# Summing up 80 modulation tiles on GpSimd instead of VectorE, in a two-block transformer kernel

## The chip, the core and the metric

The kernel runs on one core of one Trainium2 chip. The metric is the device time of one execution in microseconds (us), as the median of several runs. TensorE does matmuls, VectorE (DVE in the profile) and ScalarE (ACT) elementwise work, GpSimd (POOL) some elementwise work too, and SyncE (SP) issues all the transfers from the chip's memory.

## The reference

One sequence of 512 positions with 1024 features passes through three layers: one with sliding-window attention, one with stick-breaking attention, and one with a gated convolution and a state-space scan. The first two are modulated: a vector of 6 x 1024 numbers for each of them is computed from the condition `c`, and shifts, scales and gates the layer.

```python
cond = jax.nn.silu(c)
for i in range(DEPTH):                               # DEPTH = 2
    mod = (cond @ ada_w[i] + ada_b[i])[:, None, :]   # 1024 by 6144
    sh1, sc1, g1, sh2, sc2, g2 = jnp.split(mod, 6, axis=-1)
    h = rmsnorm(x, norm1_g[i]) * (1.0 + sc1) + sh1
    y = attention(h)        # sliding window if i == 0, stick-breaking if i == 1
    x = x + g1 * y
    h = rmsnorm(x, norm2_g[i]) * (1.0 + sc2) + sh2
    x = x + g2 * swiglu(h, w_gate[i], w_up[i], w_down[i])
```

The change concerns `cond @ ada_w[i]` alone: 2 x 6 products of a vector of 1024 with a 1024 x 1024 matrix.

## The kernel before

**The order of the work.** A list of ticks is written out once, by `score()`. Each of the five engines runs through the whole list in that order and does its own part of each tick, if it has one. So the ticks' order is every engine's program order, and engines meet only at semaphores. `woven(main, side, every)` puts one step of a side job after each `every` steps of a main one.

**The matrix work.** The weights come as 361 units of 128 x 1024 (`stream`), eight blocks of 128 x 128 each. SP loads a unit into one of three `raw` tiles (L1738), ScalarE rounds it to `whi` (L1005), and VectorE forms the rest, `wlo` (L1274). Each block is then three matmuls on TensorE (L710, L713, L714). The tick `cut(u + 3)` stands where unit u has been used up; at it ScalarE and VectorE cut unit u + 3, and SP loads unit u + 6, after VectorE's cut of unit u + 3.

**The modulation.** Its 12 pieces (j = 0 to 11) come in the order of `MODS`, each in nine steps: eight ticks `fma` (n = 8 j + k, one 128 x 1024 tile of `ada_w` each), then one `modsum`. At `fma(n)` VectorE multiplies tile n by the k-th column of `cond` and adds it into the one accumulator `modacc` (L1294 for k = 0, which only multiplies; L1297 for the seven others, one scalar_tensor_tensor each). At `modsum(j)` TensorE adds up `modacc` over the partitions with matmuls of one column (L755), and VectorE adds the bias (L1304). The next piece may write `modacc` only when TensorE has read it. In TensorE's program the matmuls of `modsum(j)` stand between those of the layer, so TensorE stops there if the eight tiles aren't in yet.

Tiles 0 to 15 are loaded at the start into room of their own (`early`). Tiles 16 to 95 pass through a ring of three: SP issues the load of tile n + 2 at the tick `fma(n)`, and waits first, in its own queue, until tile n - 1 has been used (L1750, L1751). The loads of the weight units stand in the same queue.

**Where the ticks stand.** Pieces 0 and 1 come first. Then one step follows after each of the 32 (head pair, block of rows) steps of the sliding-window attention: pieces 2, 3 and 4, and five tiles of piece 5. The other three tiles of piece 5 and pieces 6 to 11 are woven into the first feed-forward layer, one step after each six blocks. Thirty of them go into its first part, which has 32 such places; so one piece, the one that ends at `modsum(8)`, has more blocks between its steps than the others.

**GpSimd's work.** At the start it computes the angles of the rotary embedding (L1645 to L1665). During the attention it raises 128 x 8 statistics to a power at each tick `query(t)` (L1679), for which VectorE waits in `scores(t, 0)` before it can do the softmax. From the output projection on it adds up squares for the norms (L1688) and computes their roots (L1674).

Of the kernel before, what the change touches and what calls it, by code (L numbers as in the profile page):

```python
# [12 lines left out]
ALU = mybir.AluOpType  # L13
# [4 lines left out]
KD = D // P  # L18
DFF = 2816
KF = DFF // P  # L20
HALF = 12
# [485 lines left out]
def program(nc, ctx, io, ticks):  # L507
    def signal(name, by=1):
        return Signal(ctx.enter_context(nc.semaphore(name)), by)
# [4 lines left out]
    d_ada = [signal(f"d_ada{i}", 16) for i in range(3)]  # L514
    d_early = [signal(f"d_early{i}", 16) for i in range(16)]
    d_ya = [signal(f"d_ya{i}", 16) for i in range(KD)]
    t_mm, t_mod, t_norm, t_att, t_stick, t_ssd = (signal(f"t_{n}") for n in ("mm", "mod", "norm", "att", "stick", "ssd"))
    a_cut, a_half, a_ev, a_sq, a_att, a_stick, a_ssd = (
        signal(f"a_{n}") for n in ("cut", "half", "ev", "sq", "att", "stick", "ssd"))
    v_cut, v_half, v_ev, v_mod, v_norm, v_res, v_att, v_stick, v_ssd, v_conv = (  # L520
        signal(f"v_{n}") for n in ("cut", "half", "ev", "mod", "norm", "res", "att", "stick", "ssd", "conv"))
    p_sum, p_pow, p_rope, p_ssd = (signal(f"p_{n}") for n in ("sum", "pow", "rope", "ssd"))
    ya_dram = nc.dram_tensor("ya", (KD, P, S), F, kind="Internal").ap()

    place = [-(-nc.sbuf_base // 64) * 64]
# [1 line left out]
    def alloc(name, shape, dt=F, where=None):  # L527
        n = -(-4 * int(np.prod(shape[1:])) // 64) * 64
        h = nc.alloc_sbuf_tensor_at(name, shape, dt, offset=place[0] if where is None else where)
        if where is None:  # L530
            place[0] += n
        return h
# [19 lines left out]
    early = alloc("early", [P, HALF, 1024], where=early_at)  # L552
    early2 = alloc("early2", [P, 4, 1024], where=early_at - 16 * 1024)
# [17 lines left out]
    def cols(n):  # L571
        a = used[0]
        used[0] += n
        assert used[0] <= NCOL
        return small[:, a:a + n]
# [8 lines left out]
    cond = cols(8)  # L584
    mod = {(l, j): cols(8) for l in range(2) for j in range(6)}
# [8 lines left out]
    ada = [slab[:, (23 + 2 * i) * S:(25 + 2 * i) * S] for i in range(4)]  # L594
    modacc = ada[3]
# [90 lines left out]
    def tensor(e):  # L686
        w = Waits(e)
# [61 lines left out]
        def modsum(j):  # L749
            l, jj = MODS[j]  # L750
            b = take(("mod", j))
            w.wait_ge(d_in, "vec")
            w.wait_ge(v_mod, ("fma", 8 * j + 7))
            for d in range(8):
                i = e.matmul(b[:, d:d + 1], modacc[:, quarter(d)], C("one"), start=d == 0, stop=True, skip_group_check=True)  # L755
            i.then_inc(*t_mod.up(j))
            give(("mod", j), v_mod, ("add", j))
# [507 lines left out]
    def vector(e):  # L1265
        w = Waits(e)
# [16 lines left out]
                e.tensor_tensor(acc, acc, sq_of(0, d), ALU.add).then_inc(*v_norm.up(("acc", 0, d)))  # L1283

        def fma(n):
            j, k = divmod(n, KD)
            a = early[:, n, :] if n < HALF else early2[:, n - HALF, :] if n < 16 else ada[(n - 16) % 3]
            if n == 0:
                w.wait_ge(a_att, "cond")
            w.wait_ge(*((d_early[n], "in") if n < 16 else (d_ada[(n - 16) % 3], n)))  # L1290
            if k == 0:
                if j:
                    w.wait_ge(t_mod, j - 1)
                e.tensor_scalar(modacc, a, cond[:, 0:1], None, ALU.mult).then_inc(*v_mod.up(("fma", n)))  # L1294
            else:
                w.wait_ge(v_mod, ("fma", n - 1))
                e.scalar_tensor_tensor(modacc, a, cond[:, k:k + 1], modacc, ALU.mult, ALU.add).then_inc(*v_mod.up(("fma", n)))  # L1297
# [330 lines left out]
    def gpsimd(e):  # L1628
        w = Waits(e)
# [22 lines left out]
        def first():  # L1652
# [4 lines left out]
            reduce_angle(ang, turn, 1.0 / 4096, 0.0)  # L1657
            next_step(e.tensor_copy(ang2, ang))

        def angles():  # L1660
            reduce_angle(ang2, turn, 1.0, 0.25)
            next_step(e.tensor_scalar(ang2, ang2, float(np.pi / 2), None, ALU.add))
            reduce_angle(ang, turn, 1.0, 0.0)
            e.tensor_scalar(ang2, ang2, LIM, -LIM, ALU.min, ALU.max).then_inc(*p_rope.up("cos"))
            e.tensor_scalar(ang, ang, LIM, -LIM, ALU.min, ALU.max).then_inc(*p_rope.up("sin"))  # L1665
# [48 lines left out]
        def decay(g, h):  # L1714
# [3 lines left out]
            e.tensor_tensor(ex[:, P:], ex[:, P:], Ct[g % 2][:, P:], ALU.mult).then_inc(*p_ssd.up(("ex", g, h)))  # L1718

        do = {"first": first, "angles": angles, "tables": tables, "pow": pow_, "kstat": lambda: head_pow("k"), "query": head_pow, "sq": sq,  # L1720
              "evac": evac, "state": state, "decay": decay}
        for name, *a in ticks:
            if name in do:
                do[name](*a)
# [3 lines left out]
    def sync(e):  # L1728
        w = Waits(e)
# [15 lines left out]
        def fma(n):  # L1745
            while loaded[1] < min(96, n + 3):
                q = loaded[1]
                loaded[1] += 1
                if q >= 19:
                    w.wait_ge(v_mod, ("fma", q - 3))  # L1750
                e.dma_start(ada[(q - 16) % 3], ada_in(q)).then_inc(*d_ada[(q - 16) % 3].up(q))  # L1751

        def first():
# [26 lines left out]
        for n in range(16):  # L1780
            a = early[:, n, :] if n < HALF else early2[:, n - HALF, :]
            e.dma_start(a, ada_in(n)).then_inc(*d_early[n].up("in"))
        do = {"cut": lambda u: load(), "fma": fma, "first": first, "evac": evac, "fetch": fetch, "final": final}
        for name, *a in ticks:
            if name in do:
# [3 lines left out]
    engines = tensor, scalar, vector, gpsimd, sync  # L1789
    signals = [d_in, d_pos, d_out, *d_x, *d_raw, *d_ada, *d_early, *d_ya, t_mm, t_mod, t_norm, t_att, t_stick, t_ssd, a_cut, a_half,  # L1790
               a_ev, a_sq, a_att, a_stick, a_ssd, v_cut, v_half, v_ev, v_mod, v_norm, v_res, v_att, v_stick, v_ssd, v_conv, p_sum,
               p_pow, p_rope, p_ssd]
    for engine in engines:
        engine(Dry())
    for s in signals:
# [89 lines left out]
```

## Time and profile before

| | |
|---|---|
| median of 3 runs | 2571.52 us (2566.35 to 2572.07) |
| the profiled execution's own time | 2571.86 us |
| its span in the profile | 2570.0 us |
| TensorE busy (matmul) | 2435.2 us, 95% |
| VectorE busy | 1274.9 us, 50% |
| ScalarE busy | 919.7 us, 36% |
| GpSimd busy | 184.1 us, 7% |
| TensorE's granted clock, mean | 0.967 of full speed |

The shares are means over stages that differ. Matmuls overlap, so a TensorE that is busy all the time need not be at its peak. The granted clock has two levels, 1.2 and 2.4 GHz; a figure between 0.5 and 1 is a mean over both.

### The profile page before, as it was taken

Reading aid. Unit: us, or ns where it says so; the run is one execution under the profiler, and the core shown is the slowest. Engines: PE = TensorE matmul, PEld = TensorE weight load, DVE = VectorE, ACT = ScalarE, POOL = GpSimd, SP = SyncE. Lnnn points to the kernel's source line nnn. Section 1 sums busy time; section 2 is a strip of 40 time slices with the busy share of each in tenths; the row PEclk is TensorE's granted clock in tenths of the full one; section 3 lists DMA queues with packets and bytes.
Section 4 is the critical chain, followed back from the end, with each engine's and each line's share of the span. In section 5 each row is a group of like instructions: output and inputs, shape, how many; then the busy total and the mean of one; then the engine's idle time right before and its main releaser. Section 6 shows DMA issues by size and latency. Waiting matters only on the chain.

```text
span 2570.0 us, 27082 instructions
## 1 busy us (share of the span) xinstructions
PE 2435.2 (95%) x10902; PEld 1902.9 (74%) x10902; DVE 1274.9 (50%) x1954; ACT 919.7 (36%) x1468; POOL 184.1 (7%) x146
## 2 busy tenths in 40 slices
PE   3888899999899999999999999999999999999998
PEld 3655788888766656788887787768668888788886
DVE  6786455543444443433333546567674244554453
ACT  1554322122356663332233224333334322332232
POOL 7200100000100000000001000111211001000001
PEclk9988899999899998999999999999999999899999
DMA  6332255643221111233332232222112333233232
GB/s 237 124 129 100 99 193 183 207 146 98 66 66 42 50 33 41 74 98 99 99 94 95 82 97 92 90 66 66 49 58 85 112 98 99 66 98 107 91 99 74
DMA packets 70973, 250.83 MB, mean 98 GB/s; under 512 B 7872, under 2 KB 8000, under 8 KB 70848
## 3 DMA queue, kind: packets, MB, share of 16 engines
q1 hardware_dynamic: 70848, 249.11, 29.9%
q8 instruction: 86, 1.41, 0.2%
q14 instruction: 39, 0.32, 0.0%
HBM read 244.88 MB, written 4.19 MB: 97 GB/s over the span
## 4 chain that ended last, share of the span: by engine, by line
PE 88%; DVE 6%; ACT 3%; issue 2%; POOL 1%; DMA 0%; SPq 0%; POOLq 0%; DVEq 0%; ACTq 0%
PE pb L710 25%; PE pb L713 24%; PE pb L714 24%; PE pb L896 2%; DVE slab L1297 2%; PE pb L871 2%; PE pb L963 1%; PE pb L883 1%; PE pb L755 1%; PE pb L885 1%; PE pb L967 1%; ACT whi L1005 1%; PE pb L732 1%; PE pb L734 1%; PE pb L733 1%
## 5 line engine op out<-in xcount | busy, mean ns | idle before, releaser
L1274 DVE TENSOR_TENSOR wlo<-raw,whi 128x1024 fp32r<-128x1024 f32 x361 | 448.9, 1245 | 772.4 <-ACT whi L1005 772.1
L710 PE MATMUL pb<-hhi,whi 128*128 128x512 f32 x1976 | 803.1, 406 | 9.4 <-ACT hhi L1033 6.2
L713 PE MATMUL pb<-hlo,whi 128*128 128x512 f32 x1976 | 780.2, 395 | 0.6 <-DVE hlo L1335 0.5
L714 PE MATMUL pb<-hhi,wlo 128*128 128x512 f32 x1976 | 778.1, 394 | 0.0
L1005 ACT ACTIVATE whi<-raw 128x1024 fp32r<-128x1024 f32 x361 | 380.7, 1056 | 849.8 <-PE pb L714 819.3
L710 PEld LDWEIGHTS pb<-hhi,whi 128*128 128x128 f32 x1976 | 375.6, 190 | 121.5 <-issue 45.4
L713 PEld LDWEIGHTS pb<-hlo,whi 128*128 128x128 f32 x1976 | 376.2, 190 | 80.8 <-issue 4.1
L714 PEld LDWEIGHTS pb<-hhi,wlo 128*128 128x128 f32 x1976 | 375.8, 190 | 80.9
L710 PE MATMUL pb<-ahi,whi 128*128 128x512 f32 x848 | 335.1, 395 | 2.2 <-ACT ahi L1163 2.2
L713 PE MATMUL pb<-alo,whi 128*128 128x512 f32 x848 | 331.2, 391 | 0.8 <-DVE alo L1270 0.8
L714 PE MATMUL pb<-ahi,wlo 128*128 128x512 f32 x848 | 330.8, 390 | 0.0
L710 PEld LDWEIGHTS pb<-ahi,whi 128*128 128x128 f32 x848 | 159.6, 188 | 40.0 <-issue 5.8
L713 PEld LDWEIGHTS pb<-alo,whi 128*128 128x128 f32 x848 | 159.6, 188 | 34.7 <-DVE alo L1270 1.9
L714 PEld LDWEIGHTS pb<-ahi,wlo 128*128 128x128 f32 x848 | 159.6, 188 | 33.6
L1688 POOL TENSOR_TENSOR slab<-slab 128x512 f32<-128x512 f32 x44 | 56.6, 1287 | 1716.4 <-ACT slab L1024 1715.9
L1358 DVE SCALAR_TENSOR_TENSOR slab<-slab,vec 128x509 f32<-128x509 f32 (+2 forms) x132 | 99.1, 750 | 4.7
L1270 DVE TENSOR_TENSOR alo<-slab,ahi 128x512 fp32r<-128x512 f32 x90 | 62.9, 699 | 65.1 <-ACT ahi L1086 48.1
L1297 DVE SCALAR_TENSOR_TENSOR slab<-slab,small 128x1024 f32<-128x1024 f32 x70 | 89.5, 1279 | 1.5 <-DVE slab L1297 0.5
L1024 ACT ACTIVATE slab<-X 128x512 f32<-128x512 f32 x56 | 35.4, 632 | 101.4 <-DVE X L1371 60.4
L1086 ACT ACTIVATE ahi<-slab 128x512 fp32r<-128x512 f32 x66 | 41.7, 632 | 81.4 <-DVE slab L1389 81.4
L755 PE MATMUL pb<-cst,slab 128*128 128x1 f32 x192 | 28.2, 277 | 43.4 <-DVE slab L1297 42.5
L1389 DVE TENSOR_TENSOR slab<-slab,pb 128x512 f32<-128x512 f32 x66 | 45.1, 683 | 47.7 <-PE pb L714 47.7
(193 smaller groups left out, 2113.3 us busy)
## 6 DMA issues: line engine op xcount, KB each, us to landing
raw<-stream SPq DMA_DIRECT2D x361, 512.0 KB, 3.6
slab<-ada_w SPq DMA_DIRECT2D x80, 512.0 KB, 4.6
early<-ada_w SPq DMA_DIRECT2D x16, 512.0 KB, 13.3
X<-xT SPq DMA_DIRECT2D x8, 256.0 KB, 6.7
ya<-slab SPq DMA_DIRECT2D x8, 256.0 KB, 2.7
slab<-ya SPq DMA_DIRECT2D x8, 256.0 KB, 5.2
outT<-X SPq DMA_DIRECT2D x8, 256.0 KB, 2.1
cst<-consts SPq DMA_DIRECT2D x1, 582.5 KB, 3.8
```

Of the source, the lines that this page charges most:

```text
L710: e.matmul(out, wh, hi, start=s.k == 0, stop=False)
L713: e.matmul(out, wh, lo, start=False, stop=False)
L714: i = e.matmul(out, wl, hi, start=False, stop=s.last)
L755: i = e.matmul(b[:, d:d + 1], modacc[:, quarter(d)], C("one"), start=d == 0, stop=True, skip_group_check=True)
L871: e.matmul(b[:, 0:wd], k[p, quarter(j)], q[p, j * P:], start=True, stop=True, skip_group_check=True).then_inc(*t_stick.up(("z", t, h, j)))
L896: e.matmul(o[halfp(h), S - wd:], v[:, n:n + 64], AW[part_no(t, h, j) % 2][:, 0:wd], start=j == 3, stop=j == 0, skip_group_check=True).then ...
L1005: e.activation(whi[:, u % NW, :], raw[:, u % NRAW, :], ACT.Copy).then_inc(*a_cut.up(u))
L1270: e.tensor_tensor(out, src, hi.bitcast(F), ALU.subtract).then_inc(*v_half.up(key))
L1274: e.tensor_tensor(wlo[:, u % NW, :], raw[:, u % NRAW, :], whi[:, u % NW, :].bitcast(F), ALU.subtract).then_inc(*v_cut.up(u))
L1297: e.scalar_tensor_tensor(modacc, a, cond[:, k:k + 1], modacc, ALU.mult, ALU.add).then_inc(*v_mod.up(("fma", n)))
L1358: e.scalar_tensor_tensor(t[:, d:], u[:, :S - d], W(name, (width - 1 - d) * tiles + i), t[:, d:], ALU.mult, ALU.add).then_inc(*v_conv.up((k ...
L1688: e.tensor_tensor(acc, acc, sq_of(sid, d), ALU.add).then_inc(*p_sum.up((sid, d)))
```

## The change

The tiles 0 to 15 stay on VectorE. The 80 tiles 16 to 95 go to GpSimd, at the same ticks. There a tile takes two instructions instead of one: a tensor_scalar that multiplies it in place, and a tensor_tensor that adds it to `modacc`, with a wait for the first between them. A piece's first tile takes the tensor_scalar alone. TensorE's wait at `modsum(j)` and SP's wait before a load now look at GpSimd's semaphore `p_mod`. No transfer and no matmul is changed or moved.

```diff
@@ tensor: modsum @@
-            w.wait_ge(v_mod, ("fma", 8 * j + 7))
+            w.wait_ge(v_mod if j < 2 else p_mod, ("fma", 8 * j + 7))
@@ vector @@
         def fma(n):
+            if n >= 16:
+                return
             j, k = divmod(n, KD)
-            a = early[:, n, :] if n < HALF else early2[:, n - HALF, :] if n < 16 else ada[(n - 16) % 3]
+            a = early[:, n, :] if n < HALF else early2[:, n - HALF, :]
             if n == 0:
                 w.wait_ge(a_att, "cond")
-            w.wait_ge(*((d_early[n], "in") if n < 16 else (d_ada[(n - 16) % 3], n)))
+            w.wait_ge(d_early[n], "in")
@@ gpsimd @@
+        def fma(n):
+            if n < 16:
+                return
+            j, k = divmod(n, KD)
+            a = ada[(n - 16) % 3]
+            w.wait_ge(a_att, "cond")
+            w.wait_ge(d_ada[(n - 16) % 3], n)
+            if k == 0:
+                w.wait_ge(t_mod, j - 1)
+                e.tensor_scalar(modacc, a, cond[:, 0:1], None, ALU.mult).then_inc(*p_mod.up(("fma", n)))
+            else:
+                e.tensor_scalar(a, a, cond[:, k:k + 1], None, ALU.mult).then_inc(*p_mod.up(("scaled", n)))
+                w.wait_ge(p_mod, ("scaled", n))
+                e.tensor_tensor(modacc, modacc, a, ALU.add).then_inc(*p_mod.up(("fma", n)))
@@ sync: fma @@
                 if q >= 19:
-                    w.wait_ge(v_mod, ("fma", q - 3))
+                    w.wait_ge(p_mod, ("fma", q - 3))
```

On VectorE, this is what stands from the first block's softmax on, before. L1484 and L1492 belong to `scores`, L1501 and L1503 to the softmax's weights, and L1294 and L1297 are the modulation's tiles 16 and 17 (`slab` is the buffer that holds `ada`, `modacc` and most other tiles).

```order
L1492 TENSOR_SCALAR small<-small 128x1 x2
L1294 TENSOR_SCALAR slab<-slab,small 128x1024
L1484 ISA slab,small<-pb,cst 128x256
L1484 ISA small 128x1
L1484 ISA slab,small<-pb,cst 128x256
L1484 ISA small 128x1
L1492 TENSOR_SCALAR small<-small 128x1 x2
L1297 SCALAR_TENSOR_TENSOR slab<-slab,small 128x1024
L1501 TENSOR_TENSOR small<-small 128x2
L1503 RECIPROCAL small<-small 128x2
```

The same place on VectorE in the changed kernel, whose lines are two further down (L1494 is the L1492 of before):

```order
L1494 TENSOR_SCALAR small<-small 128x1 x2
L1486 ISA slab,small<-pb,cst 128x256
L1486 ISA small 128x1
L1486 ISA slab,small<-pb,cst 128x256
L1486 ISA small 128x1
L1494 TENSOR_SCALAR small<-small 128x1 x2
L1503 TENSOR_TENSOR small<-small 128x2
L1505 RECIPROCAL small<-small 128x2
```

The attention's own instructions now follow each other directly; one instruction of the modulation is gone from behind each block of rows.

On GpSimd, before, the attention's whole program is the sign of the sine table (L1669) and nine powers, followed by the sums of squares:

```order
L1669 TENSOR_SCALAR slab<-slab,cst 128x512
L1679 TENSOR_TENSOR small<-small,cst 128x8 x9
L1688 TENSOR_TENSOR slab<-slab 128x512 x6
L1674 TENSOR_TENSOR small<-small,cst 128x4
```

The same place on GpSimd in the changed kernel (L1686 is the sign, L1696 the powers, L1671 a piece's first tile, L1673 and L1675 the multiplication and addition of the others):

```order
L1686 TENSOR_SCALAR slab<-slab,cst 128x512
L1696 TENSOR_TENSOR small<-small,cst 128x8 x2
L1671 TENSOR_SCALAR slab<-slab,small 128x1024
L1673 TENSOR_SCALAR slab<-slab,small 128x1024
L1675 TENSOR_TENSOR slab<-slab 128x1024
L1673 TENSOR_SCALAR slab<-slab,small 128x1024
L1675 TENSOR_TENSOR slab<-slab 128x1024
L1696 TENSOR_TENSOR small<-small,cst 128x8
L1673 TENSOR_SCALAR slab<-slab,small 128x1024
L1675 TENSOR_TENSOR slab<-slab 128x1024
```

The power for head pair 1 (the third L1696) now stands behind three tiles of the modulation, and each later one behind three or four more.

## Rows read from the trace of the kernel before

**Rows 1.** The page: busy time by engine, and the chain by engine
```profile
PE 2435.2 (95%) x10902; PEld 1902.9 (74%) x10902; DVE 1274.9 (50%) x1954; ACT 919.7 (36%) x1468; POOL 184.1 (7%) x146
...
PE 88%; DVE 6%; ACT 3%; issue 2%; POOL 1%; DMA 0%; SPq 0%; POOLq 0%; DVEq 0%; ACTq 0%
```

**Rows 2.** Stretches: us long; busy us of PE, PEld, DVE, ACT, POOL; clock; DMA; GB/s
```profile
98.00:243.00 145.00, 130.31 (x711) 85.72 (x712) 115.86 (x379) 76.73 (x232) 14.09 (x7) 0.86 0.39 128
...
313.00:319.00 6.00, 6.00 (x23) 5.32 (x23) 1.34 (x3) 0.00 (x0) 0.00 (x0) 0.50 0.93 341
354.50:393.10 38.60, 38.60 (x182) 32.23 (x180) 21.54 (x22) 11.51 (x14) 0.00 (x0) 1.00 0.63 215
```

**Rows 3.** The chain, 80 to 560 us: by line, then TensorE's modulation sums (start, us)
```profile
by line: PE pb L710 21.3%; PE pb L713 20.5%; PE pb L714 20.3%; DVE slab L1297 4.6%; PE pb L755 4.2%; issue 3.0%; PE pb L831 2.2%; PE pb L844 1.9%; PE pb L857 1.8%; ACT whi L1005 1.7%; DVE slab L1484 1.6%; DVE slab L1507 1.6%; ACT hhi L1033 
...
127.26 2.67 PE pb L755 x16
...
168.68 1.68 PE pb L755 x16
...
218.05 1.95 PE pb L755 x16
...
312.52 3.48 PE pb L755 x16
...
354.52 1.68 PE pb L755 x16
...
393.08 1.68 PE pb L755 x16
...
439.80 1.68 PE pb L755 x16
...
516.92 1.68 PE pb L755 x16
...
556.34 1.92 PE pb L755 x16
```

**Rows 4.** VectorE's groups by line and shape, 95 to 245 us
```profile
L1297 DVE SCALAR_TENSOR_TENSOR slab<-slab,small 128x1024 f32<-128x1024 f32 x24 | 30.6, 1276 | 0.0
```

**Rows 5.** GpSimd in order of time (start us, us, instruction, idle before)
```profile
53.80 1.49 POOL L1662 TENSOR_SCALAR slab<-slab 128x512 f32<-128x512 f32 x1
55.38 0.62 POOL L1645 TENSOR_SCALAR slab<-slab 128x512 f32<-128x512 f32 x1
...
70.10 0.61 POOL L1665 TENSOR_SCALAR slab<-slab 128x512 f32<-128x512 f32 x1
79.87 1.56 POOL L1669 TENSOR_SCALAR slab<-slab,cst 128x512 f32<-128x512 f32 x1 [9.15 <-ACT slab L1048]
...
94.72 2.01 POOL L1679 TENSOR_TENSOR small<-small,cst 128x8 f32<-128x8 f32 x1 [11.65 <-DVE small L1448]
...
285.57 1.02 POOL L1674 TENSOR_TENSOR small<-small,cst 128x4 f32<-128x4 f32 x1 [6.20 <-DVE small L1318]
```

**Rows 6.** GpSimd's groups by line and shape, the whole span
```profile
L1688 POOL TENSOR_TENSOR slab<-slab 128x512 f32<-128x512 f32 x44 | 56.6, 1287 | 1716.4 <-ACT slab L1024 1715.9
L1718 POOL TENSOR_TENSOR slab<-slab 128x384 f32<-128x384 f32 x32 | 32.2, 1006 | 86.8 <-ACT slab L1238 86.8
```

**Rows 7.** One line of GpSimd: shortest, median and longest of its instructions (ns)
```profile
L1649 POOL TENSOR_SCALAR slab<-slab x9: 1489/1815/2542, 15.2 to 66.2; 128x512 f32<-128x512 f32 x9
```

**Rows 8.** VectorE in order of time, while GpSimd computes the angles
```profile
18.02 11.19 DVE L1297 SCALAR_TENSOR_TENSOR slab<-early,small,slab 128x1024 f32<-128x1024 f32 x6
```

**Rows 9.** What TensorE's matmuls waited for, 83 to 330 us (total, times, longest)
```profile
PE pb L755 <- DVE slab L1297: 3.9, 2, 3.0
```

**Rows 10.** SP's queue after a modulation sum, in order of time (start us, us)
```profile
360.07 0.33 SPq L1738 DMA_DIRECT2D raw<-stream  x1
360.45 0.43 SPq L1751 DMA_DIRECT2D slab<-ada_w  x1
```

**Rows 11.** The page: transfers of one tile (count, KB, us to landing)
```profile
slab<-ada_w SPq DMA_DIRECT2D x80, 512.0 KB, 4.6
```

## What the change is predicted to do

> **What bounds the kernel now.** I read the page first: TensorE is busy for 95% of the span and makes 88% of the chain that ended last, VectorE makes 6% of it, and GpSimd works for 184 us in all [rows 1]. So time can be won only where something stops TensorE. Then the busy time by stage. In the sliding-window attention (98 to 243 us) VectorE is busy for 116 of 145 us and the granted clock is 0.86; in the first feed-forward layer TensorE is busy for the whole of a stretch of 38.6 us at the full clock, VectorE for 21.5 us of it [rows 2]. The chain from 80 to 560 us shows what the modulation does: VectorE's additions (L1297) make 4.6% of it, 22 us, nearly all in the attention [rows 3]. The same chain gives the starts of TensorE's ten sums of `modsum(2)` to `modsum(11)`, of which the rows show all but that at 478.36: 127.3, 168.7 and 218.1 us in the attention, 312.5 at the start of the feed-forward layer, and from 354.5 on one every 38.56 us, except that of piece 8, which comes after 46.7 [rows 3]. These are the times by which GpSimd must have its eight tiles ready from now on.
>
> **What the change takes away.** In the attention VectorE loses 29 tiles. The shown group has 24 additions of 1.276 us [rows 4]; 29 tiles less their four first ones are 25, 32 us, and four multiplications at some 0.75 us make it 35 us. Of the chain this is at most the 22 us above. At the start of the feed-forward layer VectorE adds three tiles only after it has made the eight norm tiles. TensorE waits 3.0 us for the last [rows 9], and then has the half clock until 319 us [rows 2]: its sum takes 3.48 us instead of 1.68 [rows 3], and matmuls run for 3 us at half rate. That is 3.0 + 1.8 + 1.5 = 6 us, and GpSimd, which is idle after L1674 at 286.6 us [rows 5], can do these three tiles while the norm is made. **-6 us**. In the rest of the feed-forward layer the 48 tiles lay on VectorE beside a TensorE that was never idle; taking them away there is worth nothing.
>
> **What it adds: the price of a tile on GpSimd.** No row has an operation of 128 x 1024 there.
> - The addition: 384 columns take 1006 ns and 512 take 1287 [rows 6], which is 2.2 ns per column and 0.16 us fixed; 1024 columns make 2.4 us.
> - The multiplication: L1669 has the same form (one tensor, a scalar per partition, one operation) and takes 1.56 us for 512 columns [rows 5]. With the same fixed part 1024 columns take 2.95 us. The nearest lower bound is L1665, a tensor_scalar with two operations and immediate scalars, with 0.61 us [rows 5], which would give 1.06. I take 2.95, since L1662 with one operation and an immediate takes 1.49 [rows 5] and none of the nine of L1649 takes less [rows 7].
> - Between instructions that wait for each other 0.09 us passes (L1662 starts at 53.80 and lasts 1.49, the next starts at 55.38 [rows 5]).
>
> A tile costs 2.95 + 2.4 + 0.18 = 5.5 us, a first tile 3.05, a piece 3.05 + 7 x 5.5 = **41.6 us**. That is more than the 38.56 us in which TensorE comes round.
> - Beside VectorE: L1649 goes from 1.49 to 2.54 us, with a median of 1.82 [rows 7], while VectorE adds tiles back to back, which take 11.19 / 6 = 1.87 us there instead of 1.28 [rows 8]. So both are slowed where both work. In the feed-forward layer VectorE is left with 21.5 - 9.7 = 12 us in 38.6. From below the price is nothing, from above 1.05 to 2.1 us per tile, since 1024 columns are twice 512; I take 0.2 us per tile, 1.6 per piece.
>
> The Trainium skill (GPSIMD Engine Reference, Engine selection) calls single-input operations on GpSimd roughly as fast as the line, against about 2x slower ones with two inputs. By it a tile would cost about 3.7 us, an estimate, and a piece 28. L1669 speaks against it here; what it would lead to is the first rival.
>
> **The loop that forms.** TensorE waits at `modsum(j)` for GpSimd's eighth tile, and GpSimd's first tile of the next piece waits for TensorE's sum. So a piece's period is the longer of TensorE's own time and GpSimd's 41.6 + 1.6 plus the sum between them. After a stop of 3 us the sum took 3.48 us at the half clock [rows 3]; with hops 3.7. There is also the ring: the load of a piece's third tile stands in SP's queue behind a weight unit that waits for VectorE's cut. It was issued at 360.45, 5.9 us after the sum began at 354.52 [rows 10], and lands 4.6 us later [rows 11]: at 10.5, with the half clock and a cut that lies up to four blocks further on, at 13 to 17. GpSimd asks for it at 3.7 + 3.05 + 5.5 = 12.2. This costs 0 to 5 us, by how far the next cut is; I take 2 on the mean.
>
> *Feed-forward layer.* From the sum at 312.5 to the next no stop precedes, so the period is 1.7 + 43.2 = 45 (+6.4). Four periods of 38.56 become 3.7 + 43.2 + 2 = 48.9 (+10.4 each), and that of 46.7 becomes 48.9 (+2.2). Together **+50 us**.
>
> *Attention.* GpSimd starts tile 16 after the power of head pair 0, at 96.8 us [rows 5]. Piece 2 needs 43.2 us and two powers of 2.1 us that stand between its tiles: 47.4, so TensorE can sum at 144.2 instead of 127.3. Then 3.7 for the sum, 47.4 for piece 3 with its two powers, and 1 for a power whose statistics TensorE brings only after its stop: 196.3 instead of 168.7. Another 3.7 + 47.4: 247.4 instead of 218.1, +29; the sum at half clock adds 1.5, and VectorE's relief behind it gives back perhaps 2. **+29 us**. Piece 5's first five tiles need 3.05 + 4 x 5.7 = 26 us after that, and the first sum of squares stands 40 us behind the sum at 218, so they are covered. The relief of 22 us ahead of 218 is lost: VectorE waits for the powers, which wait behind tiles, and TensorE for the sums.
>
> *End.* After the last sum at half clock TensorE loses 1.8 on it and some 1.5 behind it: **+3**.
>
> Sum: -6 + 50 + 29 + 3 = +76, rounded up for the losses I can't place to +77 us. The profiled execution took 2571.86 us, 0.3 above the median of the runs, so both give **2649 us**. A measurement of this kernel can tell about 0.3% (8 us) from no change.
>
> **The rivals.**
> - *Cheap multiplication* (the faster side). If 1024 columns cost 1.06 us, as L1665 says, a tile takes 3.6 and a piece 27 us, 31 with two powers: under 38.56 and under the 41.4 us between the attention's sums. Then the 22 us on the chain and the 6 at the start come back, less a little contention: 2547. It decides at a tile of 4.8 us, a multiplication of 2.25. For it speaks only the form with two operations; against it three lines with one. Chance 0.09, 0.02 of them for a multiplication just at that point, with no change.
> - *The shared port.* The Trainium skill (SBUF - State Buffer, Who interferes with whom) says that a VectorE instruction with two inputs from SBUF and a GpSimd instruction that reads there lock each other out for the whole instruction. In rows: if each multiplication grows by twice the 1.05 us between 1.49 and 2.54 [rows 7], a tile costs 7.6, which is 1.9 us more than I took, and a piece 15 more: +46 in the three of the attention, +91 in the six others, 2786. VectorE's 1.87 us for 1.28 [rows 8] show that something of it is there; against its full size speaks that VectorE has only 12 us of work per piece left. Chance 0.12 for over 2710.
> - *Weights come late.* SP's wait for GpSimd stands ahead of weight loads. A unit is loaded three units ahead, 17 us at 0.71 us per block, of which the cut and the transfer use 7; GpSimd lags by 5 to 8. Where it ran over, up to 5 us a period would come on top, 2675. Chance 0.07.
> - The forecast, with what contention and the ring can make of it: 0.72. Its lower end has neither: periods of 45.3 (+32 in all), +18 in the attention, -6, +1: 2617. The upper end has 1.05 us of contention per tile instead of 0.2: 72 x 0.85 = 61 more, 2710.
>
> The range runs from 2605, a little below the lower end, to 2710. Faster 0.07, same 0.02, slower 0.91.
>
> **What would show it.** The new multiplication at 2.9 to 3.3 us, the addition near 2.4; GpSimd busy for some 600 us, nearly without a gap from 97 to 630 except ahead of the feed-forward layer; TensorE's L755 waiting for GpSimd at eight of ten sums, 5 us and more each in the feed-forward layer; sums there some 49 us apart; the stop at 312 gone; the stages after the last sum as long as before. I am wrong if the multiplication comes near 1 us, if VectorE's L1274 grows by more than a few tenths so that the cuts hold TensorE, or if TensorE waits for `whi` rather than for the sums.

## The result, and the profile after

The changed kernel takes **2664.86 us** (median of 4 runs, 2664.25 to 2665.01) against 2571.8 us before: a ratio of 1.0364, with a 95% interval of 1.0346 to 1.0382. It is slower by 93 us. The forecast was 2649, with a range of 2605 to 2710.

First the page: the span, the engines and the chain by engine and line, as in [rows 1].

```profile
span 2662.9 us, 27092 instructions
...
PE 2458.1 (92%) x10902; PEld 1919.4 (72%) x10902; DVE 1264.8 (47%) x1874; ACT 919.4 (35%) x1468; POOL 601.6 (23%) x296
...
PE 74%; POOL 11%; DVE 8%; ACT 3%; issue 2%; DMA 1%; SPq 0%; POOLq 0%; DVEq 0%; ACTq 0%
```

GpSimd has gone from 184 to 602 us of work and from 1% to 11% of the chain. And VectorE, from which 80 instructions were taken that lasted about 97 us, has lost only 10 us of busy time and has more of the chain than before (8% for 6%). That row is the first sign of something that the forecast did not put there.

The two new instructions and the transfers that GpSimd waited for (count, busy us, mean ns, idle before):

```profile
L1673 POOL TENSOR_SCALAR slab<-slab,small 128x1024 f32<-128x1024 f32 x70 | 214.3, 3062 | 31.0 <-DMA slab<-ada_w 31.0
L1675 POOL TENSOR_TENSOR slab<-slab 128x1024 f32<-128x1024 f32 x70 | 176.1, 2516 | 5.8
...
L1671 POOL TENSOR_SCALAR slab<-slab,small 128x1024 f32<-128x1024 f32 x10 | 28.6, 2865 | 38.0 <-PE pb L755 24.1 <-DMA slab<-ada_w 13.9
```

TensorE's sums, which answer to [rows 3], in order of time. In brackets stands how long TensorE had waited before each, and for whom.

```profile
140.95 3.58 PE L755 MATMUL pb<-cst,slab 128*128 128x1 f32 x16 [8.58 <-POOL slab L1675]
...
191.64 1.92 PE L755 MATMUL pb<-cst,slab 128*128 128x1 f32 x16 [1.77 <-DVE slab L1509]
...
243.76 2.38 PE L755 MATMUL pb<-cst,slab 128*128 128x1 f32 x16 [1.74 <-DVE small L1486]
...
341.08 1.84 PE L755 MATMUL pb<-cst,slab 128*128 128x1 f32 x16
391.86 3.54 PE L755 MATMUL pb<-cst,slab 128*128 128x1 f32 x16 [12.06 <-POOL slab L1675]
442.18 3.55 PE L755 MATMUL pb<-cst,slab 128*128 128x1 f32 x16 [8.30 <-POOL slab L1675]
494.03 1.92 PE L755 MATMUL pb<-cst,slab 128*128 128x1 f32 x16 [1.28 <-POOL slab L1675]
540.04 3.55 PE L755 MATMUL pb<-cst,slab 128*128 128x1 f32 x16 [7.26 <-POOL slab L1675]
591.59 3.55 PE L755 MATMUL pb<-cst,slab 128*128 128x1 f32 x16 [8.58 <-POOL slab L1675]
645.25 3.55 PE L755 MATMUL pb<-cst,slab 128*128 128x1 f32 x16 [10.88 <-POOL slab L1675]
```

In the feed-forward layer TensorE stops for GpSimd at all six sums, for 48 us in all, and five of the six run at the half clock. In the attention it stops for GpSimd once; at the two later sums it waits for VectorE.

GpSimd's first sum of squares behind the attention, and its power ahead of the feed-forward layer's norm, which answers to the last of [rows 5]:

```profile
288.69 2.66 POOL L1705 TENSOR_TENSOR slab<-slab 128x512 f32<-128x512 f32 x2 [4.19 <-ACT slab L1024]
...
316.05 1.04 POOL L1691 TENSOR_TENSOR small<-small,cst 128x4 f32<-128x4 f32 x1 [6.20 <-DVE small L1320]
```

Before, these stood at 258.23 and 285.57. The two traces so drift apart by 30.5 us up to there. At the sum of piece 5 the distance is 28.6 us (341.08 - 312.52), at the last sum 88.9 (645.25 - 556.34), and at the end of the span 92.9. So the attention costs 30.5 us, the start of the layer gives back 1.9, the six pieces in the layer cost 60.3, and 4.0 come behind the last sum.

The attention's large groups on VectorE in the changed kernel (96 to 285 us):

```profile
L1509 DVE TENSOR_SCALAR slab<-slab,small 128x256 f32<-128x256 f32 (+1 forms) x64 | 51.6, 846 | 1.1
L1486 DVE CUSTOM_DVE_ANT_0 slab<-pb,cst 128x256 f32<-128x256 f32 (+1 forms) x64 | 22.1, 381 | 4.5 <-PE pb L831 4.5
L1503 DVE TENSOR_TENSOR small<-small 128x2 f32<-128x2 f32 x32 | 18.8, 589 | 0.3 <-ACT small L1147 0.3
L1494 DVE TENSOR_SCALAR small<-small 128x1 f32<-128x1 f32 x64 | 14.6, 269 | 1.2
L1274 DVE TENSOR_TENSOR wlo<-raw,whi 128x1024 fp32r<-128x1024 f32 x8 | 13.9, 1745 | 11.2 <-ACT whi L1005 11.2
L1465 DVE TENSOR_TENSOR slab<-slab 128x512 f32<-128x512 f32 x8 | 9.8, 1225 | 0.3
```

And the same lines of the kernel before (96 to 256 us; they stand two lines higher):

```profile
L1484 DVE CUSTOM_DVE_ANT_0 slab<-pb,cst 128x256 f32<-128x256 f32 (+1 forms) x64 | 22.3, 387 | 5.2 <-PE pb L831 5.1
L1507 DVE TENSOR_SCALAR slab<-slab,small 128x256 f32<-128x256 f32 (+1 forms) x64 | 18.7, 334 | 1.1
L1492 DVE TENSOR_SCALAR small<-small 128x1 f32<-128x1 f32 x64 | 14.6, 269 | 1.2
L1274 DVE TENSOR_TENSOR wlo<-raw,whi 128x1024 fp32r<-128x1024 f32 x8 | 9.8, 1225 | 15.5 <-ACT whi L1005 15.5
L1463 DVE TENSOR_TENSOR slab<-slab 128x512 f32<-128x512 f32 x8 | 5.5, 692 | 0.3
```

The 64 multiplications of the softmax took 19 us and now take 52. The 32 additions of two numbers per partition, of which none took more than 157 ns before, now take 589 ns on the mean, while their median is still 152: a few of them last up to 2.33 us. With the cuts and the rotary products that is 33 + 14 + 4 + 4 = 55 us more, where 35 us were taken away. L1486, which reads one operand from PSUM, has not changed, and neither has L1494, which reads only 128 x 1 numbers from SBUF.

### The profile page after: what moved, and what is told of

It reads as the page before. It is cut to its first block, busy times and chain, and to the rows that moved or that the text cites. A ratio compares the mean times of both kernels' runs of the same rounds, so it can differ in the third digit from the quotient of the medians.

```text
span 2662.9 us, 27092 instructions
## 1 busy us (share of the span) xinstructions
PE 2458.1 (92%) x10902; PEld 1919.4 (72%) x10902; DVE 1264.8 (47%) x1874; ACT 919.4 (35%) x1468; POOL 601.6 (23%) x296
## 4 chain that ended last, share of the span: by engine, by line
PE 74%; POOL 11%; DVE 8%; ACT 3%; issue 2%; DMA 1%; SPq 0%; POOLq 0%; DVEq 0%; ACTq 0%
PE pb L710 21%; PE pb L713 20%; PE pb L714 20%; POOL slab L1673 5%; POOL slab L1675 4%; PE pb L896 2%; PE pb L871 2%; DVE wlo L1274 2%; PE pb L963 1%; PE pb L883 1%; PE pb L755 1%; ACT whi L1005 1%; DVE slab L1509 1%; DMA slab<-ada_w 1%; PE pb L885 1%
## 5 line engine op out<-in xcount | busy, mean ns | idle before, releaser
L1274 DVE TENSOR_TENSOR wlo<-raw,whi 128x1024 fp32r<-128x1024 f32 x361 | 465.0, 1291 | 807.0 <-ACT whi L1005 806.7
L1705 POOL TENSOR_TENSOR slab<-slab 128x512 f32<-128x512 f32 x44 | 56.7, 1288 | 1420.8 <-ACT slab L1024 1420.3
L1673 POOL TENSOR_SCALAR slab<-slab,small 128x1024 f32<-128x1024 f32 x70 | 214.3, 3062 | 31.0 <-DMA slab<-ada_w 31.0
L1675 POOL TENSOR_TENSOR slab<-slab 128x1024 f32<-128x1024 f32 x70 | 176.1, 2516 | 5.8
L755 PE MATMUL pb<-cst,slab 128*128 128x1 f32 x192 | 36.5, 320 | 98.4 <-POOL slab L1675 56.9
L755 PEld LDWEIGHTS pb<-cst,slab 128*128 128x128 f32 x192 | 35.9, 287 | 102.0 <-issue 82.4
L1729 POOL TENSOR_TENSOR slab<-slab 128x512 f32<-128x512 f32 x12 | 14.3, 1192 | 326.8 <-DVE slab L1574 299.5
```

The source lines that it names most:

```text
L1274: e.tensor_tensor(wlo[:, u % NW, :], raw[:, u % NRAW, :], whi[:, u % NW, :].bitcast(F), ALU.subtract).then_inc(*v_cut.up(u))
L1673: e.tensor_scalar(a, a, cond[:, k:k + 1], None, ALU.mult).then_inc(*p_mod.up(("scaled", n)))
L1675: e.tensor_tensor(modacc, modacc, a, ALU.add).then_inc(*p_mod.up(("fma", n)))
L1705: e.tensor_tensor(acc, acc, sq_of(sid, d), ALU.add).then_inc(*p_sum.up((sid, d)))
```

## The experiments

Each time is a median; the kernel before, on the same chip, took 2570.6 us beside runs 1 to 4, 2575.0 beside 5 to 8, 2569.4 beside 9 to 11 and 2566.5 beside 12.

### 1. The multiplication in another form

```diff
-                e.tensor_scalar(modacc, a, cond[:, 0:1], None, ALU.mult)...
+                e.tensor_scalar(modacc, a, cond[:, 0:1], 0.0, ALU.mult, ALU.add)...
-                e.tensor_scalar(a, a, cond[:, k:k + 1], None, ALU.mult)...
+                e.tensor_scalar(a, a, cond[:, k:k + 1], 0.0, ALU.mult, ALU.add)...
```

> The changed kernel with one edit: GpSimd's multiplication is written as a tensor_scalar with two operations (times the column of cond, plus 0.0) instead of one. Tile pace theory: the loss comes from GpSimd's time per tile, 2.85 + 2.35 us and gaps. If the form with two operations is the fast one (0.61 us for 512 columns in the trace of before), the multiplication falls to about 1.1 us, a piece to 28 us, under TensorE's 38.56, and the time to 2575 or less. Rival, form makes no difference: it stays at 2.85 us and the time at 2665. Port theory (VectorE is held up while GpSimd works, and this is what costs): the time falls only in part, to about 2590, as GpSimd's additions still take 2.35 us beside VectorE.

Measured: 2613.56 us, ratio 1.0161 (1.0136 to 1.0186). The multiplication's row (shortest, median, longest in ns) in this run:

```profile
L1673 POOL TENSOR_SCALAR slab<-slab,small x70: 1112/1132/2628, 97.9 to 586.3; 128x1024 f32<-128x1024 f32 x70
```

An addition of zero makes the instruction 2.5 times as fast, and 51 of the 93 us come back. Of the theories the pace theory holds for the feed-forward layer: its six pieces take 254.5 us between the first and the last sum, against 304.2. In the attention it fails. GpSimd, with 3.6 us for a tile, is no longer late at any of the three sums there, and yet the first sum of squares stands at 284.74 us, 26.5 later than before and only 4 sooner than in the changed kernel:

```profile
135.21 1.95 PE L755 MATMUL pb<-cst,slab 128*128 128x1 f32 x16
...
183.50 1.84 PE L755 MATMUL pb<-cst,slab 128*128 128x1 f32 x16
...
240.97 1.95 PE L755 MATMUL pb<-cst,slab 128*128 128x1 f32 x16
...
284.74 2.67 POOL L1705 TENSOR_TENSOR slab<-slab 128x512 f32<-128x512 f32 x2 [11.21 <-ACT slab L1024]
```

None of the three expectations gives the time: even the port theory had put it at 2590. It reckoned that VectorE is held up less when only the additions are long. But GpSimd is busy for 89 us from 98 to 243 us here, against 132 in the changed kernel, and VectorE's L1509 and L1503 take 52.2 and 23.8 us, no less than there (51.6 and 18.8). Why, the runs do not show.

### 2. A ring of six

```diff
+    ada = ada[:3] + [slab[:, (31 + 2 * i) * S:(33 + 2 * i) * S] for i in range(3)]
...
-            while loaded[1] < min(96, n + 3):
+            while loaded[1] < min(96, n + 6):
-                if q >= 19:
-                    w.wait_ge(p_mod, ("fma", q - 3))
+                if q >= 22:
+                    w.wait_ge(p_mod, ("fma", q - 6))
```

> The changed kernel with six tiles in the ring instead of three, so that the load of tile n + 5 is issued at tick n. Ring theory: GpSimd's waits for transfers, 45 us in all in the changed kernel, of which about 10 lie where nothing waits for it, are gone, and the time falls by 20 to 30 us, to 2635 to 2645. Rival: what GpSimd doesn't wait for the transfer it loses elsewhere in the loop with TensorE, and the time stays within 5 us of 2665.

Measured: 2649.89 us, ratio 1.0303 (1.0283 to 1.0323). It brings 15 us, less than expected. The multiplications wait for no transfer any more, and the six pieces take 281.6 us instead of 304.2, 22.5 less; but the attention's first sum of squares comes at 293.66, 5 us later than in the changed kernel. These 5 us arise between the last of the three sums, which comes 0.7 us sooner here (243.10), and the first sum of squares. TensorE is busy there for about as long in both kernels, but at a lower granted clock. This is the stretch from 243 to 296 us, first in the changed kernel and then in run 2 (columns as in [rows 2]):

```profile
243.00:296.00 53.00, 42.29 (x209) 29.79 (x210) 32.64 (x83) 20.84 (x54) 29.61 (x13) 0.81 0.24 79
...
243.00:296.00 53.00, 41.33 (x187) 27.96 (x188) 30.15 (x79) 19.14 (x52) 28.87 (x12) 0.65 0.17 64
```

What keeps the clock down for longer in run 2 no run shows.

### 3 and 4. One stage alone

```diff
+def on_pool(n):
+    return 16 <= n < 45          # run 3; run 4: n >= 45
```

Each place that names a tile's engine asks this function, and the addition waits for the tile before on whichever engine had it.

> The changed kernel, but only the attention's 29 tiles (16 to 44) on GpSimd, all others on VectorE. By stages: the two traces drift apart by 30.5 us up to the norm behind the attention. With nothing else moved the time is 2572 + 30 = 2602. If the feed-forward layer alone were to blame, as when contention with its many transfers made the loss, it would be 2572.

> The changed kernel, but only the 51 tiles of the first feed-forward layer (45 to 95) on GpSimd. By stages: 92.9 - 30.5 = 62 us are lost behind the attention, so the time is 2572 + 62 = 2634. Half clock theory: the loss per piece comes with each stop of TensorE, and six stops with 3.5 us for the sum and some 1.5 us behind it make 20 us of the 62. It is read from the starts of the sums, which should again lie 46 to 54 us apart.

Measured: 2599.15 us (1.0106, 1.0084 to 1.0128) and 2633.01 us (1.0239, 1.0217 to 1.0261). The losses are 28.6 and 62.4 us, together 91 of the 93: each stage loses nearly the same whether the other is changed or not. In run 4 the waits of the last six sums are those of the changed kernel (12.06, 8.29, 1.28, 7.26, 8.58 and 10.88 us). The half clock theory isn't settled by it, since each stop at the half clock is also a stop for GpSimd.

### 5. GpSimd works beside, and nobody waits

```diff
+        da, dm = slab[:, 31 * S:33 * S], slab[:, 33 * S:35 * S]
+        def fma(n):              # on GpSimd, in the kernel before
+            if 16 <= n < 45 and n % 2:
+                ...                      # the first time: fill da and dm with ones
+                beside(e.tensor_scalar(da, da, cond[:, 0:1], None, ALU.mult))
+                beside(e.tensor_tensor(dm, dm, da, ALU.add))
```

`beside` lets GpSimd wait for each of these instructions before the next one.

> The kernel before, with all its tiles on VectorE, and beside them GpSimd multiplies and adds a 128 x 1024 tile of its own, in both of the changed kernel's instructions, at every second tile of the attention (14 times, 76 us of work in some 150). Nobody waits for it but the powers in its own queue, and no result uses it. Port theory: VectorE's small multiplications (L1507) and additions of 128 x 2 (L1501), 0.35 and 0.15 us alone, are held up by as much as an instruction of GpSimd (2.3 us), VectorE gets 20 to 35 us more to do, and the time rises by 15 to 30 us to 2587 to 2602. Pace theory: GpSimd is never late, so the time rises by under 3 us.

Measured: 2607.42 us, ratio 1.0119 (1.0095 to 1.0143), 32 us more than the kernel before beside it. The port theory holds, and by more than it asked for. GpSimd takes nothing over here and delays no sum: TensorE's sums are fed by VectorE. One thing in its queue is needed by others, the nine powers, and they might have come late behind the added work. They did not: VectorE waits for none of them here, nor in runs 1 and 8, and in the changed kernel once, for 0.4 us. The first sum of squares comes 33 us late. This is its line, and behind it are VectorE's instructions in the attention of this run:

```profile
291.26 2.66 POOL L1705 TENSOR_TENSOR slab<-slab 128x512 f32<-128x512 f32 x2 [29.58 <-ACT slab L1024]
...
L1297 DVE SCALAR_TENSOR_TENSOR slab<-slab,small 128x1024 f32<-128x1024 f32 x25 | 46.8, 1872 | 0.0
L1507 DVE TENSOR_SCALAR slab<-slab,small 128x256 f32<-128x256 f32 x48 | 24.1, 543 | 0.8
...
L1501 DVE TENSOR_TENSOR small<-small 128x2 f32<-128x2 f32 x32 | 11.6, 363 | 0.0
```

Before, L1297 had 1276 ns [rows 4]. How the delay comes about can be seen instruction by instruction in the changed kernel (start us, us):

```profile
208.73 2.36 POOL L1675 TENSOR_TENSOR slab<-slab 128x1024 f32<-128x1024 f32 x1
209.09 2.03 DVE L1503 TENSOR_TENSOR small<-small 128x2 f32<-128x2 f32 x1
...
211.07 2.85 POOL L1673 TENSOR_SCALAR slab<-slab,small 128x1024 f32<-128x1024 f32 x1
211.15 0.17 DVE L1505 RECIPROCAL small<-small 128x2 f32<-128x2 f32 x1
```

VectorE's addition of 128 x 2 begins 0.36 us after GpSimd's and ends at 211.1, when GpSimd's has ended. So it isn't slowed by a share, as far as these times show, but stands still; and the profile counts this standing as its duration, not as a wait. The reciprocal behind it, with one input, runs in the 0.17 us that it takes in the kernel before too, beside GpSimd's next instruction.

### 6. The same in the feed-forward layer

```diff
-            if 16 <= n < 45 and n % 2:
+            if n >= 48:
```

> The kernel before, and beside it GpSimd multiplies and adds a tile of its own at each of the 48 tiles of pieces 6 to 11, in the first feed-forward layer, with nobody waiting for it. Pace theory: the feed-forward layer's loss comes only from TensorE's waiting for the sums; VectorE's cuts become longer but have time, and the kernel stays within 5 us of 2571. Port theory: VectorE's cuts, drawn out by up to one instruction of GpSimd, come too late for TensorE, and 20 us or more are lost.

Measured: 2601.71 us, ratio 1.0108 (1.0092 to 1.0123), 27 us lost, where the pace theory expected under 5. TensorE's matmuls wait 25.5 us for VectorE's L1297 at four sums, which shows that GpSimd's work costs time here too when VectorE has both its tiles and GpSimd beside it: L1297 takes 2.02 us and L1274 1.81. The sums of pieces 8, 9 and 10 (458.2, 496.8 and 536.4) are 38.6 and 39.6 us apart, almost as before, while the losses lie at the sums of pieces 5, 6, 7 and 11. GpSimd, which waits for no transfer here, begins its 48 tiles at 289 us, while the norm is still made, and the sum of piece 5 alone comes 9.2 us later than before (321.75 against 312.52). GpSimd is held up as well: its multiplications take 3.53 us on the mean. This run asks for more than the change does, which has taken the tiles off VectorE; that the layer need not lose by it once the tiles are off VectorE is what run 8 shows.

### 7. A ring of six and two accumulators in turn

```diff
-    modacc = ada[3]
+    modaccs = [ada[3], slab[:, 37 * S:39 * S]]     # piece j uses modaccs[j % 2]
...
-                w.wait_ge(t_mod, j - 1)
+                w.wait_ge(t_mod, j - 2)
```

> The changed kernel with six tiles in the ring and two accumulators that take turns, so that GpSimd's first tile of a piece no longer waits for TensorE's sum of the piece before. Loop theory: against the ring of six alone (2650) each of the six pieces of the feed-forward layer saves the 3.9 us between GpSimd's last tile and its next first one, as do those in the attention, and the time falls by 20 to 30 us to 2620 to 2630; the sums of the feed-forward layer lie some 44 us apart, GpSimd's pure work. Rival: the half clock of TensorE after a stop sets the pace, and less than 10 us come back.

Measured: 2620.92 us, ratio 1.0167 (1.0135 to 1.0199), 29 us less than with the ring alone, and far more than the rival's 10. (Three of its four executions took 2620 to 2622 us, one 2605.) The loop theory holds for the time. Its spacing does not: the sums do not lie some 44 us apart but 41.3, 41.3, 48.4, 38.6, 38.6 and 44.4. The six pieces take 252.4 us, and TensorE waits for GpSimd at two sums of six, for 2.6 and 5.6 us. GpSimd with 43 us to a piece can keep up nearly, since it goes on while TensorE is on its way to the sum. With the single accumulator the two took turns; in the changed kernel's feed-forward layer GpSimd stood still for 3.9 us at four of the sums and 2.2 at one.

### 8. All three edits

> The changed kernel with all three edits: multiplication with two operations, six tiles in the ring, two accumulators. GpSimd then is late nowhere: a piece takes some 28 us. Port theory: what is left is the attention's loss, 25 us, and the feed-forward layer loses nothing, so the time is 2592 to 2600. Pace theory for the attention: nothing is lost there either, the 6 us of the start come on top, and the time is 2565.

Measured: 2599.47 us, ratio 1.0097 (1.0082 to 1.0113). TensorE's sums from piece 6 on (chain of this run, 80 to 660 us), and from GpSimd's timeline its first sum of squares behind the attention:

```profile
376.69 1.68 PE pb L756 x16
...
415.25 1.68 PE pb L756 x16
...
461.97 1.68 PE pb L756 x16
...
500.53 1.68 PE pb L756 x16
...
539.09 1.68 PE pb L756 x16
...
577.65 1.68 PE pb L756 x16
...
284.96 2.67 POOL L1706 TENSOR_TENSOR slab<-slab 128x512 f32<-128x512 f32 x2 [21.19 <-ACT slab L1025]
```

They are 38.56 us apart again, and 46.7 for piece 8, as in [rows 3]. The feed-forward layer loses nothing while GpSimd is busy for 141 of 201 us in it. All that remains is in the attention, whose first sum of squares comes 26.7 us late. The port theory's 2592 to 2600 holds, the pace theory's 2565 falls.

### 9. Three tiles only

```diff
+def on_pool(n):
+    return 45 <= n < 48          # and the two-operation form of run 1
```

> The kernel before with only the tiles 45, 46 and 47 on GpSimd, in the form with two operations (some 3.7 us each), which stand behind the norm ahead of the first feed-forward layer; all other tiles stay on VectorE. The prediction's term for the start of the layer, alone: TensorE no longer waits 3.0 us for VectorE at the sum of piece 5, the sum takes 1.7 us instead of 3.5, and the 3 us at half clock behind it are gone, so the time falls by 3 to 6 us, to 2566 to 2569. Port theory: the norm tiles, which VectorE makes meanwhile, are held up by about as much, and the time stays within 2 us of 2572.

Measured: 2566.29 us, ratio 0.9985 (0.9971 to 0.9998), some 3 us faster by the medians, with an interval that just leaves out no change. The sum of piece 5 has no wait left and takes 1.84 instead of 3.48 us, at 310.13 instead of 312.52. This is the one place where GpSimd helps, and by no more than its term of 6 us: 3 us by the medians, 5.7 between the two traces at the last sum (550.67 against 556.34).

### 10 to 12. Another order instead

Since VectorE's time in the attention is what counts, the tiles can also be moved in time rather than to another engine.

```diff
-                next(mod, None)
+                if 4 * t + i < 21:             # run 12: 18
+                    next(mod, None)
-        run(gemm(src, K, outs(4), "m", evac=evac))
+        run(woven(gemm(src, K, outs(4), "m", evac=evac), some_mods(6 if ahead is not None else 0), 4))   # run 12: 9, 3
```

> The kernel before, all tiles on VectorE, but another order: only the first 21 steps of the attention carry a step of the modulation, six more (the end of piece 4) stand in the output projection's second half, one every four blocks, and piece 5 begins in the feed-forward layer. If VectorE's time in the attention is what costs there, 10 tiles less (13 us of the 35, of which 22 lie on the chain) bring 6 to 8 us: 2564. Rival: the tiles moved delay the residuals or the norm behind the projection, where TensorE then waits, and nothing is won or 5 us are lost.

> The order of the run before (21 steps in the attention, six in the projection) and the tiles 45, 46 and 47 on GpSimd in the form with two operations. In that order piece 5 begins with the feed-forward layer, so these three are its last but two and TensorE comes to its sum 20 us later; GpSimd must wait for VectorE's tile 44 and VectorE's next piece waits for nothing of it. Nothing is left to win at the start of the layer, so the time is that of the run before within 2 us. If the three tiles still help, it is 3 us lower.

> As the run with fewer tiles in the attention, all on VectorE, but with 18 steps in the attention and nine in the output projection's second half, one every three blocks. VectorE's time theory: three more tiles (3.8 us of VectorE) leave the attention, which ends 3 us sooner, and the projection, where VectorE has room, takes them: 2560. Rival: the projection's second half has become VectorE's limit with nine tiles (11 us) beside residuals and cuts, the norm starts later, and the time is 2563 or more.

Measured: run 10 takes 2562.83 us, ratio 0.9974 (0.9960 to 0.9988), the fastest of all. Between its trace and that of before, the attention's stretch ends 10 us sooner and the projection gives 3 us back:

```profile
248.12 2.67 POOL L1690 TENSOR_TENSOR slab<-slab 128x512 f32<-128x512 f32 x2 [30.61 <-ACT slab L1026]
...
278.76 1.02 POOL L1676 TENSOR_TENSOR small<-small,cst 128x4 f32<-128x4 f32 x1 [9.50 <-DVE small L1320]
```

Run 11, which adds GpSimd's three tiles, takes 2570.39 (1.0008, 0.9994 to 1.0022): the gain is gone. TensorE waits 4.5 us for GpSimd's addition at the sum of piece 5. Its profiled execution lasted 12 us longer than its median, so what else took the gain away is left open. Run 12 takes 2567.18 (1.0001, 0.9986 to 1.0016). There the rival holds: with nine tiles in the projection TensorE stops 5.8 us for VectorE at the sum of piece 4, and the norm's power stands at 283.00 instead of 278.76.

## Why the prediction came out as it did

**The price of a tile: right.** The multiplication was put at 2.95 us plus 0.2 and has a mean of 3.06; the addition was put at 2.4 and has 2.52. A piece costs 2.87 + 7 x 5.75 = 43.1 us, against 43.2. L1669, with the same form as the new instruction, was the row to go by, and the multiplication's price was not one of the operation but of the form: run 1 gives 1.13 us for the other one, where the prediction had estimated 1.06 from L1665. What makes the form with one operation slower no run shows. The Trainium skill (GPSIMD Engine Reference, Engine selection) calls single-input work about as fast as the line; run 1's row agrees, the changed kernel's 2.85 us does not.

**The feed-forward layer: right mechanism, one term too small.** The forecast for the six pieces was 45 + 5 x 48.9 = 289.5 us from the sum of piece 5 to the last; measured are 304.2, 14.7 more. The term that failed is that of the ring, "0 to 5 us, ... I take 2 on the mean". GpSimd's waits for the transfer, in order:

```profile
347.79 2.85 POOL L1671 TENSOR_SCALAR slab<-slab,small 128x1024 f32<-128x1024 f32 x1 [13.94 <-DMA slab<-ada_w]
351.29 2.93 POOL L1673 TENSOR_SCALAR slab<-slab,small 128x1024 f32<-128x1024 f32 x1 [0.65 <-DMA slab<-ada_w]
...
405.48 3.56 POOL L1673 TENSOR_SCALAR slab<-slab,small 128x1024 f32<-128x1024 f32 x1 [1.75 <-DMA slab<-ada_w]
...
460.01 2.86 POOL L1673 TENSOR_SCALAR slab<-slab,small 128x1024 f32<-128x1024 f32 x1 [5.93 <-DMA slab<-ada_w]
...
558.12 2.85 POOL L1673 TENSOR_SCALAR slab<-slab,small 128x1024 f32<-128x1024 f32 x1 [6.21 <-DMA slab<-ada_w]
...
609.59 3.28 POOL L1673 TENSOR_SCALAR slab<-slab,small 128x1024 f32<-128x1024 f32 x1 [6.11 <-DMA slab<-ada_w]
```

The five third tiles behind a stop wait 4.0 us on the mean (that of the piece begun at 496 has no wait), which is 10 us in all more than 2 each. And piece 6 could not begin with the sum of piece 5, which ended at 342.9, but only at 347.8, when its first tile had landed: 4.9 us that had no term. Both come to 15 us, which is the size of the miss in this stage. Run 2 confirms it: with room in the ring the stage takes 22.5 us less. Of the stage's 60 us more than before, the ring has 22, the turns at the single accumulator 29 (run 7 against run 2), and the other 9 are left in run 7. TensorE stopped for GpSimd at seven of the ten sums where the prediction looked for eight, and at one of them for 1.3 us where it looked for 5 and more.

**The attention: right size, wrong cause.** The forecast was +29 us, "TensorE can sum at 144.2", 196.3 and 247.4. The sums came at 141.0, 191.6 and 243.8, and the stage lost 30.5. But the step that failed is the reason given for it: GpSimd's pace. Only at the first of the three sums did TensorE wait for GpSimd. Run 1 and run 8, in which GpSimd is never late, still lose 26.5 and 26.7 us in this stage, and run 5, in which GpSimd takes nothing over, loses 33. So the loss is VectorE's, which GpSimd's work holds up by 55 us while it is relieved of 35. The pace has at most the other 4 us. The prediction also had VectorE wait for the powers behind GpSimd's tiles; it waited for one of them, for 0.4 us. That both accounts give nearly the same sum is chance. VectorE's busy time from 96 us to the first sum of squares shows most of the loss: 126.7 us before, 151.5 in run 1 and 148.3 in run 8, which is 25 and 22 us more where the stage loses 26.5 and 26.7. The rest is open. The granted clock there is 0.83 and 0.81 in the two runs and 0.87 before, which may have a share; no run separates it.

**The rival of the shared port: the mechanism was there, its price stood on the wrong engine.** It was taken as a longer multiplication on GpSimd, with up to 1.9 us more per tile and 2786 us. GpSimd is held up too, but little: its multiplication has a median of 2.852 us and a mean of 3.062, with a longest of 4.89, and the addition 2.391 and 2.516, which is 0.34 us per tile instead of 1.9. The dear part is VectorE's short instructions, which wait for GpSimd's long ones. The Trainium skill (SBUF — State Buffer, Who interferes with whom) states that an instruction of VectorE with two SBUF inputs, or one in a two-port mode, and a GpSimd instruction that reads SBUF exclude each other for the whole instruction, and that one with at most one SBUF input outside those modes does not contend. The trace agrees where it can tell: the 128 x 2 additions with two SBUF inputs take up to 2.3 us for 0.15, and the PSUM readers L1486 stay at 0.38. The softmax's multiplications, with one tensor input, take up to 2.5 us, so by that sentence they run in a two-port mode; no view shows the mode. The forecast looked at rows of long instructions on both sides [rows 7, 8], where the loss is a part of the duration. It should have asked for VectorE's many short ones in the attention: 96 of 0.15 to 0.35 us.

**The rival of the cheap multiplication** expected 2547 once a multiplication costs 1.06 us. Run 1 has nearly that price and takes 2613.56: the condition was met, and the gain did not come, because VectorE was held up in the attention, and in the layer 10.7 us remained, which are gone in run 8 with the longer ring and the second accumulator.

**The start of the layer and the end.** The start was put at -6 us, 3 of them before the sum: the sum came 1.9 us sooner relative to the norm, and took 1.84 us for 3.48. TensorE reached it 1 us late. Run 9, which has this term alone, is 3 us faster by the medians. Behind the last sum 4.0 us are lost, for +3 forecast.

**Weights come late** did not happen: from 340 to 650 us the only matmuls of TensorE that waited for another engine are those of the sums.

## What to carry to other kernels

Work moved to GpSimd is not free for VectorE even when the two share no data: here VectorE's instructions with two inputs from SBUF, and the multiplications of 128 x 256 there, could stand still until GpSimd's instruction had ended, so count VectorE's short instructions in the stage, and what a wait of up to one of GpSimd's instructions for each would make, before counting what it is relieved of. The profile books this under VectorE's busy time, so compare durations by line and not waits. Where two engines take turns at one accumulator and one ring, a second accumulator and a longer ring are worth as much as a faster instruction (29 and 22 us in the feed-forward layer here, against 50 for the form); and work that is in the way in one stage may have room in the next on the same engine, as in run 10, which gained 0.26% and was the fastest of these runs, while one step further, in run 12, the gain was gone.

## What the runs showed of the hardware

- A tensor_scalar of 128 x 1024 on GpSimd takes 2.85 us with one operation and 1.13 with two (times a scalar per partition, plus 0.0), by the medians of 70 each.
- An addition of 128 x 2 on VectorE lasts up to 2.33 us beside GpSimd in the changed kernel, and 0.15 in the kernel before.
- After each stop of TensorE of 3.0 us and more at a sum, in all these runs, the sum took 3.5 us instead of 1.7 to 1.9, half the rate. After shorter stops it differed: 1.92 us behind stops of 1.28 and 1.77 us in the changed kernel and 2.38 behind one of 1.74, 1.92 behind 2.61 us in run 7 and 3.54 behind 2.59 in run 5. In run 10, with fewer stops in the attention, the granted clock from 98 to 243 us was 0.94, against 0.86 [rows 2].
